# Two transformer blocks in float32: reading the modulation columns, and the place of h, at the changes of blocks

**Trace summary.** The page is one execution under the profiler, slowest core; times in us unless marked ns, Lnnn a source line. Parts: engine busy times, 40 slices in busy tenths (PEclk is TensorE's granted clock), DMA queues, the critical chain, the costliest instruction groups (busy, mean ns, idle before and its releaser), DMA issues.

```text
span 1801.7 us, 25660 instructions
## 1 busy us (share of the span) xinstructions
PE 1786.6 (99%) x8394; PEld 1469.6 (82%) x8394; DVE 1246.4 (69%) x1669; ACT 906.4 (50%) x1289; POOL 124.1 (7%) x217
## 2 busy tenths in 40 slices
PE   9999999999999999999999999999999999999998
PEld 7777778887888888888888888888888888888886
DVE  5678779768977776777678767666665654554545
ACT  6766674545445454544445455444444444444443
POOL 1011101010000000211000101000000000000000
PEclk9999999999999999999999999999999999999999
DMA  9778779564866767788888957778876555555554
GB/s 357 255 257 280 248 253 342 172 213 149 282 213 219 247 193 262 240 308 281 290 282 284 324 172 258 256 255 254 253 231 184 185 184 191 195 193 191 195 190 140
DMA packets 181374, 427.01 MB, mean 237 GB/s; under 512 B 15568, under 2 KB 16064, under 8 KB 180928
## 3 DMA queue, kind: packets, MB, share of 16 engines
q1 hardware_dynamic: 152864, 322.30, 53.5%
q0 software_dynamic: 28304, 103.89, 18.1%
q10 hardware_dynamic: 144, 0.03, 0.0%
HBM read 424.07 MB, written 2.10 MB: 237 GB/s over the span
## 4 chain that ended last, share of the span: by engine, by line
PE 95%; DVE 2%; DMA 1%; ACT 1%; SPq 0%; issue 0%; DVEq 0%; ACTq 0%
PE bank L1914 30%; PE bank L1916 30%; PE bank L1915 29%; PE bank L1973 2%; DMA raw<-in_w_in_a 1%; PE bank L2124 1%; PE bank L2104 1%; DVE w_lo L1208 0%; PE bank L2241 0%; PE bank L2093 0%; PE bank L2248 0%; PE bank L2090 0%; DVE x L1246 0%; PE bank L1949 0%; ACT y L676 0%; PE bank L2254 0%
## 5 line engine op out<-in xcount | busy, mean ns | idle before, releaser
L1208 DVE TENSOR_TENSOR w_lo<-raw,w_hi 128x1024 fp32r<-128x1024 f32 x605 | 730.3, 1212 | 431.6 <-ACT w_hi L670 430.4
L670 ACT ACTIVATE w_hi<-raw 128x1024 fp32r<-128x1024 f32 x605 | 633.3, 1050 | 715.1 <-PE bank L1916 656.9
L1914 PE MATMUL bank<-w_hi,h_hi 128*128 128x512 f32 x2272 | 897.1, 395 | 3.0 <-DVE w_lo L1353 1.1
L1916 PE MATMUL bank<-w_hi,h_lo 128*128 128x512 f32 x2272 | 885.5, 390 | 0.0
L1915 PE MATMUL bank<-w_lo,h_hi 128*128 128x512 f32 x2272 | 884.5, 389 | 0.0
L1914 PEld LDWEIGHTS bank<-w_hi,h_hi 128*128 128x128 f32 x2272 | 426.6, 188 | 94.1 <-issue 5.4
L1916 PEld LDWEIGHTS bank<-w_hi,h_lo 128*128 128x128 f32 x2272 | 426.5, 188 | 90.3
L1915 PEld LDWEIGHTS bank<-w_lo,h_hi 128*128 128x128 f32 x2272 | 427.0, 188 | 85.0
L574 POOL DMA_DIRECT2D ada_raw<-in_w_ada x160 | 84.7, 529 | 964.9 <-DVE acc_a L1218 718.5
L1218 DVE SCALAR_TENSOR_TENSOR acc_a<-ada_raw,cond,acc_a 128x1024 f32<-128x1024 f32 x112 | 143.3, 1280 | 10.9 <-DMA ada_raw<-in_w_ada 10.9
L1218 DVE SCALAR_TENSOR_TENSOR acc_b<-ada_raw,cond,acc_b 128x1024 f32<-128x1024 f32 x48 | 64.3, 1340 | 2.4 <-DMA ada_raw<-in_w_ada 2.4
(11 more groups left out here) (209 smaller groups left out, 970.5 us busy)
## 6 DMA issues: line engine op xcount, KB each, us to landing
raw<-in_w_ff SPq DMA_DIRECT2D x256, 512.0 KB, 4.5
raw<-in_w_in SPq DMA_DIRECT2D x176, 512.0 KB, 4.5
ada_raw<-in_w_ada POOLq DMA_DIRECT2D x160, 512.0 KB, 4.9
raw<-in_w_in_a SPq DMA_DIRECT2D x69, 512.0 KB, 4.9
ada_more<-in_w_ada POOLq DMA_DIRECT2D x32, 512.0 KB, 6.1
raw<-in_w_out_a SPq DMA_DIRECT2D x32, 512.0 KB, 6.1
raw<-in_w_o SPq DMA_DIRECT2D x32, 512.0 KB, 5.1
raw<-in_w_moba SPq DMA_DIRECT2D x16, 512.0 KB, 4.5
```

The costliest lines, as they stand in the source:

```text
L670: act.activation(used(w_hi, turn, s), used(raw, turn, s), ACT.Copy).then_inc(hi_ready, 1)
L1208: dve.tensor_tensor(used(w_lo, turn, s), used(raw, turn, s), used(w_hi, turn, s).bitcast(F32), ALU.subtract).then_inc(lo_ready, 1)
L1914: pe.matmul(out_ap, hi, rhs_hi, start=start, stop=False)
L1916: return pe.matmul(out_ap, lo, rhs_hi, start=False, stop=stop)
```

**Old kernel.**

| | before |
|---|---|
| median of 3 executions (lowest to highest) | 1805.51 us (1802.76 to 1807.63) |
| the profiled execution's own time; its span | 1803.65 us; 1801.7 us |
| PE, PEld busy | 1786.6 us (99%), 1469.6 us (82%) |
| DVE, ACT, POOL busy | 1246.4 us (69%), 906.4 us (50%), 124.1 us (7%) |
| granted clock of TensorE, mean | 0.999 of full |
| chain that ended last | PE 95%, DVE 2%, DMA 1%, ACT 1% |
| PE waiting for pre_gain (L1391), both changes | 1.2 us in 2 waits |

**Task.**

```python
x = first_block(x, ...)                      # x + rmsnorm((attention * silu(z)) @ w_out)
mod = silu(c) @ w_ada + b_ada                # 6 x 2048
sh1, sc1, gt1, sh2, sc2, gt2 = split(mod, 6)
h = rmsnorm(x, g_pre_mix) * (1.0 + sc1) + sh1    # first change of blocks
proj = h @ w_in
...
x = x + gt1 * rmsnorm(y, g_post_mix)
h = rmsnorm(x, g_pre_ffn) * (1.0 + sc2) + sh2    # second change of blocks
f = square(relu(h @ w_ff1)) @ w_ff2
x = x + gt2 * rmsnorm(f, g_post_ffn)
```

**Patch.** At the end of `residual_turn` VectorE calls `read_mod` ahead of the split of unit 1 and no longer behind it. In the loop of `norm_turn` ScalarE makes h_hi of unit s + 2 ahead of the split of unit s + 3, and VectorE makes h_lo of unit s + 2 ahead of it. `read_rest` is called in the loop's second pass and no longer in its first.

```diff
@@ ScalarE, norm_turn
                 for s in range(UPT):
-                    split(turn, s + AHEAD)
                     if s + 2 < UPT:
                         norm_hi(r, s + 2)
+                    split(turn, s + AHEAD)
@@ VectorE, residual_turn
                 back_stats(r)
+                read_mod(r)
                 split(turn, UPT + 1)
-                read_mod(r)
                 norm_first(r, pre_gain)
                 split(turn, UPT + 2)
@@ VectorE, norm_turn
                 for s in range(UPT):
+                    if s == 1:
+                        read_rest(r)
+                    if s + 2 < UPT:
+                        norm_lo(r, s + 2)
                     split(turn, s + AHEAD)
-                    if r and s == 0:
-                        read_rest(r)
                     if s + 3 < UPT:
                         norm_scale(r, s + 3, gain)
-                    if s + 2 < UPT:
-                        norm_lo(r, s + 2)
```

**Predicted.** TensorE, busy 99% of the span, was taken as the bound, with only its gaps at the two changes of blocks to be won. A loss of about 1.1 us at each made +2.3 us, so 1807.8 us, with a range from 1803.8 to 1810.8.

**Effect.** The kernel needs nearly the same time, 0.19% more.

| | before | after |
|---|---|---|
| median of 16 executions each (lowest to highest) | 1804.30 us (1802.76 to 1808.64) | 1807.91 us (1806.81 to 1809.52) |
| the profiled execution's own time; its span | 1803.65; 1801.7 us | 1809.12; 1807.4 us |
| PE waiting for pre_gain (L1391) | 1.2 us in 2 waits | none |
| PE waiting for h_lo (L1330), both changes | none | 1.9 us in 4 waits |
| PE waiting for w_lo (L1208), 340 to 1110 us | none | 2.6 us in 2 waits |

The ratio is 1.0019 with a 95% interval of 1.0013 to 1.0026: slower by 3.6 us. The forecast was 1807.8 us, +2.3 us on the median of three executions that stood ahead of it. The profiled execution is one of the longer ones of its kernel, that of before one of the shorter, so their difference (5.5 us) is more than the change.

A forecast was written before the change was run, and what follows sets the result against it.

The forecast's parts named there:

- The gain from the early reading: Head of each change of blocks: no TensorE wait for pre_gain, first product about 0.5 us earlier, VectorE's scaling hardly moved.
- The prediction's other side: Unit loop: the chain hides if h's lead is larger or links overlap more (3.2 us a turn suffices); 1804.5 us.
- The round of 3.6 us: Unit loop: scaling to h_hi 0.58 us, two h_hi 0.8, w_hi 1.06, w_lo 1.1, as one chain each turn.
- The hold of 0.4 us by the moved reading of the shift: Unit loop: the moved reading of the shift holds ScalarE 0.4 us once, ahead of unit 7's scaling.
- Unit 7's scaling: VectorE, first change: 361.2 + 0.4 + 4 x 3.6 = 376.0, with the unit's second h_lo ending 2.0 us later.
- The end of a change, +1.1 us: Unit 7 at each change: TensorE could begin at 376.5, waits for h_lo, which ends at 378.0, and ends about 1.1 us later.
- Twice that is +2.3 us: Whole kernel: the loss of about 1.1 us, taken at both changes of blocks, makes +2.3 us, 0.13%.

**Why the direction and the mechanism were right, and the size short.**

**The main cause.** The change made each round of the first turn after a change of blocks one dependent chain over two engines: VectorE scales, ScalarE rounds h_hi, only then rounds the next weights to w_hi, VectorE subtracts them to w_lo, and only then scales again. A round took 3.55 us, where it took 2.71 us before. TensorE takes 3.2 us for each of the first four units, which carry transposes, and 2.7 us for each of the last four. It waited for h_lo ahead of the last two units, 0.43 and 0.53 us, and each change of blocks ended 1.3 and 1.0 us later. With ScalarE's two calls put back in their old order and all else of the change kept, a round took 2.99 us, no wait for h_lo was left, and each change of blocks ended 0.56 us earlier than in the kernel before; the kernel took 1804.15 us beside 1804.30 of the kernel before and 1807.91 with the whole change. With ScalarE's new order, VectorE's old one and the early reading a round took 3.55 us and the kernel 1810.38 us. So it is ScalarE's new order that closes the chain. The two chains are 2.3 of the measured 3.6 us; most of the rest came in the turn behind the first change, where VectorE's new order sent a weight load and another load of 2 MB out together (the step that was mis-sized, below).

**The gain from the early reading: right at the head, and it needs VectorE's new order.** The prediction had the first product 0.5 us earlier and VectorE's scaling unmoved at 353.6. The product came 0.46 us earlier, the scaling at 353.50. The prediction's other side, 2 x 0.5 us won where the chain hides, held in the trace when only ScalarE's order was put back. It did not hold when the early reading was done alone: unit 2 then waited 0.38 us for its h_lo and the kernel took 1804.30 us, the same as before. VectorE's new order is what makes room for the gain, and ScalarE's takes it away.

**The round of 3.6 us.** The chain of scaling, h_hi, w_hi and w_lo was put at 3.6 us a round; its four terms make 3.54, and 3.55 was measured. The hold of 0.4 us by the moved reading of the shift was 0.46 (one round of 4.01 us). Unit 7's scaling was put at 376.0 and came at 375.77.

**The end of a change, +1.1 us.** Unit 7 began 0.89 us later, corrected for an execution that ran 0.08 us ahead. Up to the next turn the products behind that wait added 0.2 us (the first of them took 0.50 us and not 0.39). The last 0.2 us of the first change's 1.32 came there, where a product waited 0.61 us for the rotation of the results (rope_b) and not 0.39; VectorE had two splits to do just ahead of the rotation. The second change, with no rotation behind it, cost 1.0 us. The sum of the two is 2.3 us, the +2.3 us of the forecast, though the rotation was no term of it.

**The step that was mis-sized: "Twice that is +2.3 us".** The median rose by 3.6 us (2.3 to 4.7 by the interval). That the forecast of 1807.8 us met the measured 1807.91 is luck: it stood on a median of 1805.51 us for the kernel before, which over 16 executions is 1804.30, 1.2 us lower, and it left out 1.3 us of loss. The sum stopped at the turn's last product and left out what the last h_lo releases. GpSimd waits for the last h_lo before it loads the next gain (1 MB, into the memory of the scratch) and two tiles of modulation (1 MB). In the kernel before this went out at 374.37, in the changed kernel at 378.01:

```profile
374.37 0.56 POOL L594 DMA_DIRECT2D post_gain<-in_g_post_mix  x1 [8.61 <-DVE h_lo L1330]
```

```profile
378.01 0.56 POOL L594 DMA_DIRECT2D post_gain<-in_g_post_mix  x1 [10.67 <-DVE h_lo L1330]
```

In the kernel before, an 80 KB weight load of the next turn had gone out 1.06 us ahead of it and landed in 2.2 us; in the changed kernel it went out 0.03 us ahead, took 6.2 us, and the 512 KB behind it took 8.5 (7.0 before). The distance is set by VectorE's new order, in which the last h_lo stands ahead of the w_lo for which this load waits. ScalarE then waited 9.4 us for weight loads instead of 2.4, and TensorE 1.24 us for w_lo. In two traces of the changed kernel this turn lost 1.54 and 0.92 us. Two chains and this turn make 3.2 to 3.9 us, and 3.6 was measured. With the load held back until about 410 us and all else of the change kept, it lost 0.01 us and the kernel took 1806.16 us, 1.6 us less than the changed one beside it, and 1.7 us above the kernel before. Those 1.7 us, with an interval from -0.2 to 3.1, do not contradict the two chains' 2.3 us. The late start is not what costs: with ScalarE's new order and VectorE's old one the load went out later still, at 379.25, the 80 KB were 1.06 us ahead of it again, the turn lost 0.01 us, and the 6.1 us by which that kernel is slower are the two chains' 2.9 and 3.0. The four traces with VectorE's new order and the load in its old place lost 0.5 to 1.5 us there. That the distance to this one weight load decides it was not tried by itself.

The Trainium skill, DMA: Bandwidth & Descriptors, "Issuing engines are not separate DMA queues", states that transfers started by different engines end up on the same 16 DMA engines and interleave. By that page, loads issued by GpSimd and by SyncE have to share, and the traces agree: the 512 KB weight load that SyncE issued beside GpSimd's 2 MB took 8.5 us to land, and 3.7 us with the 2 MB held back.

**What stays open.** Near 1045 us, far behind anything that the change touches, five traces of eight show TensorE waiting 0.5 to 1.8 us for w_lo behind late modulation and weight loads. The traces of the kernel before, of the one with ScalarE's new order and VectorE's old one, and of the one with the load held back have no such wait, and a lag that grows by under 0.3 us. The kernel with the early reading alone had 1.0 us of it in its trace and still the median of before, so it is not shown to be a part of the loss, and what sets it was not tried.

**What to carry to other kernels.**

When two instructions swap places on one engine, follow a full round over all engines and compare its length with the consumer's pitch: work that is ready early (here the weights' rounding) is slack-filling only as long as it stands ahead of an instruction that has to wait. A wait at the head of a turn is worth only the distance to the next limit behind it, so look at what the consumer meets next when it comes earlier. Then ask what the instructions that swapped places release: here the gain's load went out 0.03 us behind a weight load instead of 1.06 us, and that weight load landed in 6.2 us instead of 2.2.

**What the runs showed of the hardware that was not expected.**

Nothing of the engines was unexpected: the waits for h_lo repeated to within 0.03 us between two executions. Transfers did not repeat in that way. The turn behind the first change of blocks, with GpSimd's 2 MB issued 0.24 us after unit 7's first product, cost TensorE 1.24 us of wait in one execution of the changed kernel and 0.62 us in another; the 512 KB weight load issued beside them took 8.5 us to land in the first and 7.9 us in the second.
